# Group B's values leave the input projection with tokens on partitions

## The diff under test

The four value tiles of group B move to the end of stage one and are computed two at a time with the tokens as the stationary operand: for each of 12 tiles of 128 tokens, 8 x 3 matmuls of 256 columns (two pairs of heads). ScalarE scales each result by the token's factor and SyncE stores it to a new tensor `values` whose rows are tokens. In stage two `vraw`, the transposes and the copies of group B go; each block of `VF` is loaded from `values` by two DMAs of 128 partitions x 2 x 512 bytes. Since the values come last, the parts of the other bodies are now keys and queries in turn. Slot 1 of bodies 0 to 4 held v, q, k, v, q and now holds v, q, k, q, k; body 5 held k, v and now q, k.

```diff
-        BODIES = N_IN // 2
-        PART = {(i, slot): "vqk"[(row - NA_TILES) % 3]
-                for i in range(BODIES) for slot, row in ((0, 2 * i), (1, NA_TILES + i if i < NA_TILES else 2 * i + 1))
+        BODIES, VALUE_BODY = N_IN // 2, N_IN // 2 - 2
+        PART = {(i, slot): "v" if row == NA_TILES else "kq"[(row - NA_TILES) % 2]
+                for i in range(VALUE_BODY) for slot, row in ((0, 2 * i), (1, NA_TILES + i if i < NA_TILES else 2 * i + 1))
                 if slot or i >= NA_TILES}
+        TOKEN_TILES, VALUE_BUFS = T // P, 6
+        VALUES = 2 * TOKEN_TILES
...
+            def store_values(x):
+                i, t = divmod(x, TOKEN_TILES)
+                sp.wait_ge(vt_out, x + 1)
+                for r in range(P // GRID):
+                    row = t // 2 * BLOCK_KEYS + t % 2 * (P // GRID) + r
+                    dst = bass.AP(tensor=a["values_tensor"], offset=(2 * i * T + row) * P, ap=[[VROWS * P, GRID], [T * P, 2], [1, P]])
+                    nc.sync.dma_start(dst, value_out[cols(r, GRID), x % VALUE_BUFS, :].rearrange("p (a n) -> p a n", a=2)).then_inc(vt_st[x // HALF_BUFS % 2], 16)
...
+            def value_tile(x):
+                i, t = divmod(x, TOKEN_TILES)
+                if t == 0:
+                    pe.wait_ge(w_lo, 2 * (VALUE_BODY + i) + 2)
+                if x < VALUE_BUFS:
+                    pe.wait_ge(b_ev if x >= G else a_ev, 3 * (VALUE_BODY - 1) + x % G + 1)
+                else:
+                    pe.wait_ge(vt_out, x - VALUE_BUFS + 1)
+                wh, wl = value_weights(VALUE_BODY + i)
+                out = ps[:, x % VALUE_BUFS, 0:2 * P].rearrange("p (a n) -> p a n", a=2)
+                for k in range(KT):
+                    mm = three_pass(out, NH[:, k, cols(t, P)], NL[:, k, cols(t, P)], wh[:, :, cols(k, P)], wl[:, :, cols(k, P)], k == 0, k == KT - 1)
+                if t == TOKEN_TILES - 1:
+                    mm.then_inc(w_done, 2)
+                else:
+                    mm.then_inc(vt_rdy, 1)
...
-            with pe.Fori(NA_TILES + 1, BODIES) as i:
-                for second in range(2):
-                    for g in range(G):
-                        main(i, g, second)
+            for second in range(2):
+                for g in range(G):
+                    main(VALUE_BODY - 1, g, second)
+            for x in range(VALUES):
+                value_tile(x)
...
+            def value_hi(n):
+                act.wait_ge(w_sc, n + 1)
+                if n < 2 * VALUE_BODY + 2:
+                    act.wait_ge(q_fin, 3 * NA_TILES)
+                else:
+                    act.wait_ge(w_done, n - 3)
+                wh, _ = value_weights(n // 2)
+                nc.scalar.activation(wh[:, n % 2, :], raw[:, n % 2, :], ACT.Copy).then_inc(w_hi, 1)
+
+            def value_scaled(x):
+                if x == 0:
+                    act.wait_ge(st_r, G)
+                value_done(act, x)
+                if x >= VALUE_BUFS and x % HALF_BUFS == 0:
+                    values_stored(act, x // HALF_BUFS % 2, x // VALUE_BUFS)
+                t = x % TOKEN_TILES
+                nc.scalar.activation(value_out[:, x % VALUE_BUFS, :], ps[:, x % VALUE_BUFS, 0:2 * P], ACT.Copy, scale=tok_r[:, t:t + 1]).then_inc(vt_out, 1)
...
+            for x in range(VALUES):
+                value_scaled(x)
+                if x in (1, 3):
+                    value_hi(2 * VALUE_BODY + 2 + x // 2)
...
+            def value_lo(n):
+                dve.wait_ge(w_hi, n + 1)
+                wh, wl = value_weights(n // 2)
+                nc.vector.tensor_tensor(wl[:, n % 2, :], raw[:, n % 2, :], wh[:, n % 2, :].bitcast(F32), ALU.subtract).then_inc(w_lo, 1)
...
+        def load_block(i, n):
+
+            for half in range(2):
+                at = n * BLOCK_KEYS + NA_LEFT[2 * half] * VROWS
+                src = bass.AP(tensor=a["values_tensor"], offset=i * (T * P) + at * P, ap=[[P, P], [NA_LEFT[1] * VROWS * P, 2], [1, P]])
+                nc.sync.dma_start(VF[n][:, 2 * half:2 * half + 2, :], src).then_inc(vf_ld[VALUES_OF[n]], 16)
...
+                        weighed(i, 4)
+                        load_block(i, 0)
+                        load_block(i, 1)
+                weighed(i, 5)
+                load_block(i, 2)
+                weighed(i, 6)
+                for n in range(3, VBLOCKS):
+                    load_block(i, n)
...
-            def values_b(p, block):
-                if block == 0:
-                    pe.wait_ge(v_ld["B"], (p - NPAIR_A) * 16 + 16)
-                pe.wait_ge(v_free, value_fills(p, block) + V_FREE)
-                pe.sem_inc(pe_passed, 1)
-                for j, left in enumerate(NA_LEFT):
-                    at = block * BLOCK_KEYS + left * VROWS
-                    mm = nc.tensor.transpose(ps[:, VBANK, cols(j, P)], vraw[:, at:at + P], ident[:, :])
...
-                    pe.wait_ge(v_free, value_fills(p, sum(KEY_BLOCKS[m // 4])) + V_FREE)
+                    pe.wait_ge(vf_ld[m // 4], values_landed(p, m // 4))
...
-            def values_b(p, block):
-                act.wait_ge(v_rdy, value_fills(p, block) + 1)
-                dst, src = value_part(block)
-                nc.scalar.activation(dst, src, ACT.Copy).then_inc(v_free, 1)
...
-    plain = [640 + k] + [768 + 512 * part + P * i + k for i in range(4) for part in range(3)]
+    plain = [640 + k] + [768 + 512 * part + P * i + k for i in range(4) for part in range(2)] + [1792 + P * i + k for i in range(4)]
```

More of the change, by code:

```diff
@@ L191, in build @@
         qsh = nc.alloc_sbuf_tensor_at("qsh", [P, 2, GT], F32R, offset=c.at)
+        VWH, VWL = over("VWH", X0, [2, D], F32R, 6 * KB), over("VWL", X0, [2, D], F32R, 26 * KB)
+        value_out = over("value_out", X0, [6, 2 * P], F32, 14 * KB)
         accx = c("accx", [2, GT])
@@ L207, in build @@
         PF = nc.alloc_sbuf_tensor_at("PF", [P, 2, 3, 2 * P], F32, offset=probs_home)
-        VF = [nc.alloc_sbuf_tensor_at(f"VF{n}", [P, len(NA_LEFT), P], F32, offset=probs_home + (6 + 2 * n + 2 * (n > 2)) * KB) for n in range(VBLOCKS)]
+        VF = [nc.alloc_sbuf_tensor_at(f"VF{n}", [P, len(NA_LEFT), P], F32, offset=X0 + 2 * n * KB if n < 3 else probs_home + 2 * n * KB) for n in range(VBLOCKS)]
         lows_home = c.at
@@ L361, in rms_std, with rms_recip @@
             nc.scalar.activation(tok_std[:, 0:n], ps[:, bank, 0:n], ACT.Sqrt, bias=eps[:, 0:1]).then_inc(st_std, 1)
-        def rms_recip(dve, call, n):
+        def rms_recip(dve, call, n, at=0):
             dve.wait_ge(st_std, call)
-            nc.vector.reciprocal(tok_r[:, 0:n], tok_std[:, 0:n]).then_inc(st_r, 1)
+            nc.vector.reciprocal(tok_r[:, at:at + n], tok_std[:, 0:n]).then_inc(st_r, 1)
         def rms_spread(pe, call, b, number, bank, free=None):
@@ L405, in stores_before, with value_done, value_weights @@
             return sum({"v": 16, "q": 64, "k": 80}[PART[x]] for x in PART if x[1] == slot and x[0] < i)
+        vt_rdy, vt_out = sem("vt_rdy"), sem("vt_out")
+        def value_done(eng, x):
+            i, t = divmod(x, TOKEN_TILES)
+            if t == TOKEN_TILES - 1:
+                eng.wait_ge(w_done, 2 * (VALUE_BODY + i) + 2)
+            else:
+                eng.wait_ge(vt_rdy, (TOKEN_TILES - 1) * i + t + 1)
+        def value_weights(i):
+            return (WH, WL) if i > VALUE_BODY else (VWH, VWL)
         g_ld, begun, k_hi, k_lo, mk_ld, mk_hi, mk_st = (sem(x) for x in ("g_ld", "begun", "k_hi", "k_lo", "mk_ld", "mk_hi", "mk_st"))
@@ L435, in build, with values_stored @@
         POOLED = KT - 2
+        vt_st, VT_BASE = [c_ld, mk_st], [16 * len(SMALL), 16]
+        HALF_BUFS = VALUE_BUFS // 2
+        def values_stored(eng, half, n):
+            eng.wait_ge(vt_st[half], VT_BASE[half] + n * (32 * HALF_BUFS))
         def s1_sync(sp):
@@ L460, in store_plain @@
                     is_key = PART[i, slot] == "k"
-                    n = (row - NA_TILES - 1) // 3 * 2 + is_key
+                    n = row - NA_TILES - 1
                     for s in range(2):
@@ L477, in s1_sync @@
                     load_weight(sp, i * 2 + 3, 1)
+                if i >= VALUE_BODY:
+                    for x in range(TOKEN_TILES):
+                        store_values((i - VALUE_BODY) * TOKEN_TILES + x)
+                    continue
                 if i >= NA_TILES:
@@ L498, in s1_sync @@
                     load_keys("A", 0, 0)
-                    load_values("A", 0)
+                    load_values()
             sp.wait_ge(t_ldc, 16 * len(LATER))
@@ L549, in spread @@
             def spread(g):
-                rms_spread(pe, g + 1, 0, g + 1, ROWBANK, g if g else None)
+                rms_spread(pe, g + 1, g, g + 1, ROWBANK, g if g else None)
             def slice_of(n, g, k):
@@ L696, in body @@
                     std(i - 1, 2)
-                if i < BODIES - 1:
+                if i == VALUE_BODY - 1:
+                    value_hi(2 * VALUE_BODY)
+                else:
                     split_hi(act, i * 2 + 2, 0, i * 2 + 3)
@@ L702, in body @@
```

(92 more changed lines are left out.)

4 lines of the change are left out of this document (removed).

## The program it belongs to

```python
n = _rmsnorm(h, attn_norm[i])
proj = n @ w_in[i]
qa, ka, va, qb, kb, vb = jnp.split(proj, splits, axis=-1)
...
def row_fn(args):          # neighbourhood attention, one grid row of queries
    k_strip = lax.dynamic_slice_in_dim(kg, r0, kh, axis=1)
    v_strip = lax.dynamic_slice_in_dim(vg, r0, kh, axis=1)
    ...
    p = jax.nn.softmax(sc.reshape(b, h, GRID_W, kh * GRID_W), axis=-1)
    return jnp.einsum('bhqik,bikhd->bqhd', p, v_strip)
```

## Baseline

| | |
|---|---|
| time, median of 3 | 2060.61 us |
| profiled execution, its own time | 2061.84 us |
| its span | 2060.1 us |
| granted TensorE clock, mean | 0.987 |
| TensorE (PE) busy | 2006.7 us, 97% |
| weight loads (PEld) busy | 1603.2 us, 78% |
| VectorE (DVE) busy | 1442.2 us, 70% |
| ScalarE (ACT) busy | 837.9 us, 41% |
| GpSimd (POOL) busy | 489.6 us, 24% |

### Its profile

How to read it: one execution, slowest core, us unless ns; L and a number is a source line. 1 busy time by engine, 2 the same in 40 slices (tenths; PEclk the granted TensorE clock), 3 DMA queues, 4 the chain that set the end, 5 groups by cost and what they waited for, 6 DMA issues and landing times.

```text
span 2060.1 us, 28702 instructions
## 1 busy us (share of the span) xinstructions
PE 2006.7 (97%) x9858; PEld 1603.2 (78%) x9858; DVE 1442.2 (70%) x1806; ACT 837.9 (41%) x1336; POOL 489.6 (24%) x339
## 2 busy tenths in 40 slices
PE   8999999999999999999999999999999999999996
PEld 6778887655667788788888888888888887887885
DVE  6799834888867866797656755665678876974546
ACT  6232212444467821354433443443345333354223
POOL 4113112767732133201211221122100000122101
PEclk9999999999999999999999999999999999999998
DMA  5152666521178342202222122222246433550003
GB/s 189 44 165 87 210 173 177 112 46 23 32 184 176 70 180 75 93 25 91 84 92 92 56 92 87 93 70 92 92 174 229 169 123 138 182 186 30 33 31 123
DMA packets 96729, 227.47 MB, mean 110 GB/s; under 512 B 26768, under 2 KB 27152, under 8 KB 96656
## 3 DMA queue, kind: packets, MB, share of 16 engines
q1 hardware_dynamic: 95792, 225.38, 35.4%
q10 hardware_dynamic: 864, 1.13, 0.2%
HBM read 156.75 MB, written 69.73 MB: 110 GB/s over the span
## 4 chain that ended last, share of the span: by engine, by line
PE 77%; DVE 9%; issue 6%; ACT 3%; DMA 2%; POOL 1%; SPq 1%; ACTq 0%; DVEq 0%; POOLq 0%
PE ps L333 22%; PE ps L334 22%; PE ps L335 22%; PE ps L1298 2%; DVE qstd L755 1%; PE ps L1244 1%; PE ps L1252 1%; DMA raw<-in_w 1%; DVE qt L768 1%; POOL key_sum L1154 1%; PE ps L1229 1%; PE ps L1332 1%; DMA KLB<-qkl 1%; PE ps L1308 1%; PE ps L1216 1%
## 5 line engine op out<-in xcount | busy, mean ns | idle before, releaser
L333 PE MATMUL ps<-NH,WH 128*128 128x512 f32 x840 | 336.6, 401 | 17.5 <-DVE WL L738 9.0
L334 PE MATMUL ps<-NL,WH 128*128 128x512 f32 x840 | 333.0, 396 | 0.0
L335 PE MATMUL ps<-NH,WL 128*128 128x512 f32 x840 | 333.0, 396 | 0.0
L333 PE MATMUL ps<-NH,AH 128*128 128x512 f32 x528 | 205.7, 390 | 0.0
L335 PE MATMUL ps<-NH,AL 128*128 128x512 f32 x528 | 205.6, 389 | 0.0
L334 PE MATMUL ps<-NL,AH 128*128 128x512 f32 x528 | 205.6, 389 | 0.0
L333 PEld LDWEIGHTS ps<-NH,WH 128*128 128x128 f32 x840 | 161.4, 192 | 55.8 <-DVE NL L732 8.7
L335 PEld LDWEIGHTS ps<-NH,WL 128*128 128x128 f32 x840 | 161.2, 192 | 34.5
L334 PEld LDWEIGHTS ps<-NL,WH 128*128 128x128 f32 x840 | 161.5, 192 | 32.8
L2274 POOL TENSOR_TENSOR S_raw<-A_raw 128x512 f32<-128x512 f32 x40 | 53.0, 1326 | 425.1 <-PE ps L335 377.7
L334 PE MATMUL ps<-ZS 128*128 128x512 f32 x300 | 116.8, 389 | 0.0
(11 more groups left out here) (295 smaller groups left out, 4489.2 us busy)
## 6 DMA issues: line engine op xcount, KB each, us to landing
raw<-in_w SPq DMA_DIRECT2D x58, 512.0 KB, 4.3
A_raw<-in_wu SPq DMA_DIRECT2D x84, 256.0 KB, 2.7
act<-ca SPq DMA_DIRECT2D x22, 768.0 KB, 3.3
RA<-in_w SPq DMA_DIRECT2D x12, 768.0 KB, 6.2
xst<-in_xT SPq DMA_DIRECT2D x24, 256.0 KB, 3.4
H<-in_xT SPq DMA_DIRECT2D x8, 768.0 KB, 8.7
RB<-act SPq DMA_DIRECT2D x8, 768.0 KB, 5.7
out_yT<-H SPq DMA_DIRECT2D x24, 256.0 KB, 2.1
```

What stands on the lines that cost most here:

```text
L333: nc.tensor.matmul(out, wh, xh, start=first, stop=False, skip_group_check=onto)
L334: nc.tensor.matmul(out, wh, xl, start=False, stop=False, skip_group_check=onto)
L335: return nc.tensor.matmul(out, wl, xh, start=False, stop=last, skip_group_check=onto)
```

## Measured

Run time went up by 1.0%.

| | before | after |
|---|---|---|
| time, median of 5 runs each | 2057.25 us (2054.89 to 2061.07) | 2081.17 us (2076.30 to 2081.82) |
| ratio after / before | | 1.0105, 95% interval 1.0091 to 1.0118 |
| profiled execution, span | 2060.1 us | 2080.0 us |
| granted clock, mean | 0.987 | 0.983 |
| TensorE busy | 2006.7 us | 2007.4 us |

The ratio is not the quotient of the two medians, which is 1.0116 and lies inside the interval.

The account below looks back on a forecast made before the run. TensorE was taken to set the time where the change acts. The terms +4.4 +4 -10 -2 +3 sum to -0.6 us, taking 2060.61 to about 2060 us, with 2046 to 2074 us to hold it 8 times in 10.

Parts of the forecast that it names:

- The pitch of the products: Stage one, group B's values: 576 products of 256 columns at 0.12 us take 69.1 us against 64.7 for 288, +4.4 us.
- The order of the parts: Stage one: value parts become query and key parts with VectorE near its limit; fourth body gets a key part, about +4 us.
- The transposes and the keys that came late before: Stage two: 96 transposes go, -10 us; the load of vraw no longer stands ahead of late keys, -2 us.
- The late value blocks: Stage two: value loads, 1.5 MB a pair against 0.77, queue behind queries and keys; +1 us for each of three pairs, +3.
- The strongest way to end slower: Stage two: late value blocks stop TensorE 5 to 6 us in each of three pairs, clock falls behind, +15 us, 2075 us.

## Looking back

### Why the prediction was wrong

The forecast was 2060 us with 2046 to 2074 us as its range; 2081.17 us was measured, 1.05% above before. Two causes make up the loss, and both are waits for something that is loaded late.

The first is a stop in stage one that no term of the sum held. ScalarE empties the banks of the value products, and its program puts the high parts of the last two value weights after the second and fourth of 24 tiles. Their load is issued at 296 us, behind the stores and thirteen loads of group A's operands; ScalarE stands for 24.3 us, the six banks fill, TensorE stops for 9.0 us and then runs for 6 us near half clock. The value products took 81.2 us. Issuing the load of those two weights 22 us earlier, with nothing else changed, made that 69.5 us and brought the kernel from a ratio of 1.0105 to 1.0073. With ScalarE's two instructions moved behind the ninth and tenth tile instead, the stretch up to group A was 71.3 us where it had been 81.5, and the ratio 1.0069. The Trainium skill, "PSUM — Partial Sum Buffer", section "Engine vs sequencer instructions", says that ScalarE's queue is strictly first in, first out. The trace agrees: ScalarE was idle for 24.31 us while tiles that it could have emptied were waiting.

The second is the loads of value blocks for the last three pairs of group B, which the sum had at 3 us. TensorE waited 7.6 us for them, and without them these pairs took 91.7 us in place of 100.3. With these loads left out alone (the pairs then weigh the first pair's values) the ratio was 1.0050; with the stop gone as well it was 1.0008 (0.9990 to 1.0025).

In the traces the stop is the larger one, 12 us against 8.6. In the times it is the other way round: the stop is worth 7 us with the loads in place and 9 without them, the loads 11 us with the stop in place and 13 without it. Each of these differences is uncertain by some 5 or 6 us, so the runs show two causes that together hold the whole loss, and don't rank them.

Point by point:

- The pitch of the products. The forecast read 0.12 us for a 256-column product and 69.1 us for 576 of them, +4.4. This was right: the trace has 0.12 us from start to start at full clock, and 69.5 us where nothing stops it. The step that failed stands behind it: it took the pitch for the whole cost of the move and didn't ask when the weights of the second half arrive and what ScalarE does until then. This left 12 us out of the sum. The diff had ScalarE's order, and the trace of before had GpSimd's 41.5 us of waiting for the load of the last weights, until 302 us.
- The order of the parts. Forecast +4, since VectorE was near its limit and the fourth body was said to get a key part, like the body behind which 16 products had been lost. Measured: 6 us (ratio 1.0029, 1.0016 to 1.0041) in the kernel before with the order alone changed. TensorE waited 6.5 us for `qsl`, which VectorE makes for the norm of group A's tiles, where it had waited 3.4. The size was near, but the reading of the diff was wrong, and this part is luck: the fourth body gets a query part in place of values, and the key part comes one body later. The new wait (3.4 us, ended at 180.6 us) falls right behind the fourth body, so the loss came behind a query part, where the forecast had read from an earlier body that query parts cost little. Whether VectorE was late by this part itself or had not caught up from the key part ahead of it, no run tells.
- The transposes and the keys that came late before. Forecast -10 for the transposes, from 15.3 us of busy time, and -2 for taking the load of `vraw` out of the keys' way. With the block loads left out, three pairs fell from 99.4 to 91.7 us, 7.7 us; with the first pair's 2.2 us in the changed kernel that is 9.9. It holds both terms, which can't be told apart, so 12 was forecast for what came to about 10. TensorE no longer waits for the keys' low parts in the changed kernel, but in the first pair it now waits 0.8 us for the mask part of the keys, behind three value blocks that are loaded ahead of them.
- The late value blocks. Forecast +3. Measured: 7.6 us of waiting in three stops, and three pairs that were 8.6 us longer than without the loads. This term was mis-sized by a factor of three, and by more in the times. It was right that they stand behind queries and keys in a full queue (DMA share 0.94 to 1.02 in the first three pairs). It was wrong to count bytes alone. DMA share times length, summed over the four pairs, is 112 us after and 90 us where both the blocks and the early stop were taken away. So the blocks of three pairs (4.7 MB in pieces of 512 bytes) cost the queue 22 us, 7 us a pair, an estimate from these two sums; the forecast had set 1.5 MB against 0.77 MB and seen 0.77 MB more. Loading them ahead of the second head's queries and keys made it worse (ratio 1.0131, 18.4 us of waits for keys), since SyncE then stands waiting for the old blocks to be used up.
- The strongest way to end slower was said to be these blocks, with stops of 5 to 6 us in each of three pairs and a clock that falls behind them, 2075 us. The stops came, but at 4.0, 1.1 and 2.5 us, and the clock fell in one pair only (0.95). By themselves they don't make the 2081 us.

By its ledger: stage one was forecast at +8 and came to +20; group B at -9 and came to -1. Taking both causes away gave +1.6 us (-2 to +5 us). That agrees with the terms as they were measured: 4.2 us for the products (69.5 us against 65.3 for 288 products at 0.2267 us), 6 for the order and -9.9 for the transposes and keys, +0.3 in sum. The forecast's own terms without the blocks, +4.4 +4 -10 -2, make -3.6 us, which lies just outside the interval. So even with the two causes away the runs show no gain.

What stays open is the size of each cause in the total time, and the clock. Group B ran at full clock in all four pairs before, and at 0.95 to 0.99 on average in the changed kernel, in both variants without the early stop and in the one with both causes away. With the stop alone taken away its pairs took 4.5 to 5 us longer than in the changed kernel. Why the clock fell more often then, the runs don't tell.

### What to carry to other kernels

When an engine takes over the emptying of PSUM banks, write down its program around that work, item by item, with the time at which each item's input arrives. One early item with a late input stops the banks, and a few banks of slack (here six, 17 us of products) hide less than the input is late. When a tile that was loaded whole is loaded in small pieces, price the queue's time and not the bytes, and ask what the loads stand behind and what stands behind them. Removing work from the busiest engine pays only if what comes in its place is there in time.

### What the runs showed of the hardware

- Products of 256 columns over 128 x 128 float32r weights, each with weights of its own, ran one every 0.12 us at full clock, with the weight loads busy all the time (69.15 of 69.50 us). Two of them take 0.24 us against 0.2267 us for one of 512 columns (273.22 to 275.94 us in the kernel before, twelve of them), so twice the weight loads cost 6%, not 100%. At half clock the pitch was 0.21 us.
- Loads in pieces of 512 bytes took 22 us of the queue's time for 4.7 MB (an estimate from DMA share times window length in two kernels, 112 and 90 us), while the three loads of `vraw`, 2.4 MB in rows of 6 KB, account for about 4 us by the same reckoning (95 and 90 us). The Trainium skill, "Perfetto Trace Analysis", section "DMA Optimizations", says that small DMAs (under 2 KB) have a significant overhead per transfer. Each load here is of 128 KB, in pieces of 512 bytes. If the sentence is taken to hold for the pieces, the difference between the two kinds of load agrees with it.
- After the 9.0 us stop the clock came back only near 317 us, so the stop cost some 2.4 us more than its length: 30 products in the 6 us from 311 us on, where the full clock makes 50.
